# Moving eight projections in among the differences of a pooling mixer, and splitting a normalisation in three

## The chip, the cores and the metric

One Trainium2 chip, eight cores. Every core runs the same program on its own share of the batch: one prompt of 2048 tokens and 16 running sequences of 8 new tokens, 2176 columns of 1024 channels. The metric is the device time of the slowest core in microseconds, the median of several executions. The cores don't talk to each other; each reads all weights.

## The reference, cut to what matters

Two layers. Layer 0 is a causal pooling mixer, layer 1 a spatial-gating mixer, each followed by a squared-ReLU MLP; every sub-layer begins with an RMS norm that is modulated by a shift and a scale from a conditioning vector, and ends with a gated residual. The change lies in layer 0's mixer and in the norm that follows it.

```python
def modulate(x, g, shift, scale):
    return rms_norm(x, g) * (1 + scale) + shift

# pool_mixer: four channel groups of 256, windows 2, 4, 8, 16
mean = (window sum of h over the last w tokens) / min(w, pos + 1)
d = mean - h
y = einsum('blgc,gcd->blgd', d, w_pool) * pool_scale

# trunk
h = modulate(x, norm_g[i, 0], sh1, sc1)
x = x + g1 * mixer(h)
h = modulate(x, norm_g[i, 1], sh2, sc2)
x = x + g2 * channel_mlp(h, mlp_w1[i], mlp_w2[i])
```

## The kernel before

All activations stay on the chip, channels on the partitions: `xT` (the residual stream, fp32) and `hT` (the modulated input, bf16) are eight chunks `dc` of 128 channels by 2176 columns. The columns are worked in five groups: groups 0 to 3 are 512 prompt columns each, group 4 is the 128 sample columns. Weights pass through a ring of six buffers of 1 MB; a buffer's next load is issued from the POOL queue (L267) when `done_piece` is called for the old one.

`S.add` appends an operation to the list of one engine (`pe`, `act`, `dve`, `pool`, `sp`) and derives the semaphore waits from the regions that it reads and writes. So each engine executes its operations in the order in which the program adds them, and an operation that waits holds up all behind it in its own list. No planner reorders anything.

`pool_mixer` runs over the five groups. For each it writes eight differences `dT` on DVE (L543 to L564 for prompt groups: 1 to 4 tensor_tensor operations of 512 columns each, longer windows for later chunks; L572 to L586 for samples). Then it calls `mid_group`, then projects: for each of eight output chunks two matmuls on `dT` (L597) and two on `hT` with the negated weights (L604), into one of three PSUM banks `psB`, followed by the residual on DVE, `add_residual` (L431: `xT += gate * psB`; L437 and L440 for samples). At the end of a group `after_group` takes three weight pieces of the next layer's conditioning ("ada pieces"): each is 32 small matmuls into the one bank `psM` (L295), four evictions on ACT (L302), and the issue of a new weight load.

`norm_group(0, 1, g)` is the norm and modulation between mixer and MLP for one group. Its part `stats` squares the eight chunks on ACT (L350), sums them over the partitions with eight matmuls by a matrix of ones into `psS` (L353), moves the sum on DVE (L358) and makes the reciprocal root on ACT with Ln and Exp (L361, L363). Its part `mod` writes `hT` on DVE (L383, eight times) and adds the shift, here on ACT (L387, eight times). Groups 0, 1 and 2 are normalised inside the mixer, one group late, by `mid_group` of groups 1, 2 and 3; groups 3 and 4 are done at the head of the MLP.

After the mixer the first MLP begins on PE with L459 on group 0.

Of the kernel before, what the change touches and what calls it, by code (L numbers as in the profile page):

```python
# [11 lines left out]
NDC = 8  # L12
# [122 lines left out]
def build_program():  # L135
# [207 lines left out]
    def norm_group(l, k, g, pool_layout=False, final=False, part="all", shift_eng="dve"):  # L343
        vA = k
        vsh = 0 if k == 0 else 3
        for (t0, n) in [GROUPS[g]]:
          if part in ("all", "stats"):
            for dc in range(NDC):
                si = nxt("sq", 5)
                S.add("act", lambda e, si=si, dc=dc, t0=t0, n=n: e.activation(  # L350
                    out=sq[si].ap()[:, 0:n], in_=xT.ap()[:, dc, t0:t0 + n], func=AF.Square),
                    reads=[(("xT", dc), t0, t0 + n)], writes=[(("sq", si), 0, 512)])
                S.add("pe", lambda e, si=si, dc=dc, n=n: e.matmul(  # L353
                    psS.ap()[:, 0:n], ones.ap(), sq[si].ap()[:, 0:n], start=(dc == 0), stop=(dc == NDC - 1)),
                    reads=[(("sq", si), 0, 512), ("ones", 0, 1)], writes=[("psS", 0, 512)])
            ri = nxt("rstd", 2)
            R = rstd[ri].ap()[:, 0:n]
# [157 lines left out]

    def pool_mixer(after_group=None, mid_group=None):
        l = 0
# [7 lines left out]
        dT = [aT[0].ap()[:, i, :] for i in range(4)] + [aT[1].ap()[:, i, :] for i in range(4)]  # L525
        dreg = [[(("aT", 0), i * 512, (i + 1) * 512)] for i in range(4)] + [[(("aT", 1), i * 512, (i + 1) * 512)] for i in range(4)]
        for g, (t0, n) in enumerate(GROUPS):
            for dc in range(NDC):
                gi = dc // 2
                w = 2 ** (gi + 1)  # L530
# [36 lines left out]
                else:  # L567
# [6 lines left out]
                    else:  # L574
# [5 lines left out]
                        while lev < w:  # L580
# [7 lines left out]
                            reads=hreg + [Preg[cur]], writes=dreg[dc])  # L588
            if mid_group is not None:
                mid_group(g)  # L590
            for dcout in range(NDC):
                gi, oc = dcout // 2, dcout % 2
                bi = nxt("B", 3)
                pso = psB[bi].ap()[:, 0:n]
                for cc in range(2):
                    k_ = gi * 2 + cc
                    S.add("pe", lambda e, pso=pso, k_=k_, oc=oc, cc=cc, n=n, g=g: e.matmul(  # L597
                        pso, wv[:, k_, oc * 128:(oc + 1) * 128], dT[k_][:, 0:n],
                        start=(cc == 0), stop=(cc == 1 and g == 4)),
                        reads=[("aux4k", 0, 1)] + dreg[k_], writes=[(("psB", bi), 0, 512)])  # L600
                if g < 4:
                    for cc in range(2):
                        k_ = gi * 2 + cc
                        S.add("pe", lambda e, pso=pso, k_=k_, oc=oc, cc=cc, n=n, t0=t0: e.matmul(  # L604
                            pso, Wn[:, k_, oc * 128:(oc + 1) * 128], hT.ap()[:, k_, 16 + t0:16 + t0 + n],
                            start=False, stop=(cc == 1)),
                            reads=[SCR(8320 + k_ * 512, 8320 + (k_ + 1) * 512), (("hT", k_), 16 + t0, 16 + t0 + n)],
                            writes=[(("psB", bi), 0, 512)])
                add_residual(0, 2, (("psB", bi), 0, 512), pso, dcout, g)
            if after_group is not None:  # L610
# [202 lines left out]
    ada1 = list(range(12))  # L813

    def pm_mid(g):
        if 1 <= g <= 3:
            norm_group(0, 1, g - 1, shift_eng="act")

    def pm_after(g):
        for _ in range(3):  # L820
            if ada1:
                ada_piece(1, ada1.pop(0))
    pool_mixer(after_group=pm_after, mid_group=pm_mid)
    while ada1:
# [90 lines left out]
```

How the kernel before makes its waits and increments, by code:

```python
                def body(eng, ops=self.ops[e], e=e):  # L105
                    waited = {}
                    for op in ops:
                        need = {}
                        for d in op.deps:
                            sem, val = d.sigval
                            k = id(sem)
                            if k not in need or need[k][1] < val:
                                need[k] = (sem, val)
                        for k, (sem, val) in need.items():
                            if waited.get(k, 0) >= val:
                                continue
                            eng.wait_ge(sem, val)
                            waited[k] = val
                        ins = op.emit(eng)
                        if op.stream is not None:
                            ins.then_inc(op.sigval[0], 16)
                        elif op.signal:
                            ins.then_inc(op.sigval[0], 1)
                    if e == "sp":
                        for s, (sem, val) in final.items():
                            if waited.get(id(sem), 0) < val:
                                eng.wait_ge(sem, val)
                        for e2 in ENGS:
                            if e2 != e and ecount[e2] > 0:
                                eng.wait_ge(esem[e2], ecount[e2])
```

## Time and profile before

| | us |
|---|---|
| median of the runs shown (two: 1691.39 and 1693.38) | 1692.38 |
| the profiled execution | 1691.8 |
| span of its slowest core, on which the rows below are | 1690.3 |
| spans of the eight cores | 1682.2 to 1690.3 |
| PE, DVE and ACT busy | 1342.5, 881.2, 596.1 |

The profile shows one execution. Every row of a timeline gives the start in us from the begin of the span, the duration in us (of a run of like instructions together, with their count behind the x), the engine, the line, the operation with its output and inputs, and in square brackets how long the engine stood idle before it and which instruction released it.

### The profile page before, as it was taken

Reading aid. Unit: us, or ns where it says so; the run is one execution under the profiler, and the core shown is the slowest. Engines: PE = TensorE matmul, PEld = TensorE weight load, DVE = VectorE, ACT = ScalarE, POOL = GpSimd, SP = SyncE. Lnnn points to the kernel's source line nnn. Section 1 sums busy time; section 2 is a strip of 40 time slices with the busy share of each in tenths; the row PEclk is TensorE's granted clock in tenths of the full one; section 3 lists DMA queues with packets and bytes.
Section 4 is the critical chain, followed back from the end, with each engine's and each line's share of the span. In section 5 each row is a group of like instructions: output and inputs, shape, how many; then the busy total and the mean of one; then the engine's idle time right before and its main releaser. Section 6 shows DMA issues by size and latency. Waiting matters only on the chain.

```text
span 1690.3 us, 22236 instructions; the slowest of 8 cores (1682.2 to 1690.3 us)
## 1 busy us (share of the span) xinstructions
PE 1342.5 (79%) x7314; PEld 622.6 (37%) x7314; DVE 881.2 (52%) x1695; ACT 596.1 (35%) x1221; POOL 65.1 (4%) x86
## 2 busy tenths in 40 slices
PE   0233666999999999996897967639999999999982
PEld 0111222444444444432333323323444444444431
DVE  0248775544535445448565566446443544444478
ACT  0450534233243343344422505314334333333452
POOL 2010110000000000000000000100000000000000
PEclk9855777999999999998988978769999999999996
DMA  9999984023113113111300000190311311300023
GB/s 202 196 162 143 149 121 63 5 46 50 19 32 51 26 25 51 26 26 26 57 1 1 1 1 13 12 157 1 51 26 26 51 26 26 51 1 1 1 84 128
DMA packets 75055, 90.05 MB, mean 53 GB/s; under 512 B 4400, under 2 KB 57904, under 8 KB 74928
## 3 DMA queue, kind: packets, MB, share of 16 engines
q0 software_dynamic: 58400, 66.30, 27.1%
q1 hardware_dynamic: 16544, 22.33, 4.4%
q8 instruction: 63, 1.03, 0.2%
q14 instruction: 48, 0.39, 0.1%
HBM read 144.36 MB, written 11.01 MB: 92 GB/s over the span
## 4 chain that ended last, share of the span: by engine, by line
PE 65%; DVE 18%; issue 6%; DMA 4%; ACT 4%; another core or an unknown queue 1%; DVEq 1%; POOL 0%; ACTq 0%; SPq 0%; POOLq 0%
PE psB L484 27%; PE psA L459 26%; PE psB L750 4%; DVE hT_sb L383 4%; DMA ring<-w_ada 3%; PE psS L353 2%; DVE scr L437 2%; PE psA L659 1%; PE psA L673 1%; DVE xT_sb L440 1%; DVE hT_sb L391 1%; DMA btile<-bsp_pack 1%; DVE xT_sb L373 1%; DVE psA L740 1%
## 5 line engine op out<-in xcount | busy, mean ns | idle before, releaser
L431 DVE SCALAR_TENSOR_TENSOR xT_sb<-psB,modT,xT_sb 128x512 f32<-128x512 f32 x544 | 406.5, 751 | 362.1 <-PE psB L484 304.8
L484 PE MATMUL psB<-aT,ring 128*128 128x512 bf16 (+1 forms) x2560 | 506.8, 352 | 56.1 <-DVE scr L437 43.1
L459 PE MATMUL psA<-hT_sb,ring 128*128 128x512 bf16 (+1 forms) x2560 | 489.2, 350 | 7.3 <-ACT aT L465 7.3
L465 ACT ACTIVATE aT<-psA 128x512 bf16<-128x512 f32 (+1 forms) x320 | 169.7, 530 | 609.9 <-PE psA L459 609.8
L484 PEld LDWEIGHTS psB<-aT,ring 128*128 128x128 bf16 x2560 | 233.4, 99 | 316.1 <-issue 81.2
L459 PEld LDWEIGHTS psA<-hT_sb,ring 128*128 128x128 bf16 x2560 | 231.0, 98 | 253.3 <-issue 14.9
L467 ACT ACTIVATE aT<-aT 128x512 bf16<-128x512 bf16 (+1 forms) x320 | 181.0, 566 | 30.6 <-ACT aT L465 1.5
L350 ACT ACTIVATE sq<-xT_sb 128x512 bf16<-128x512 f32 (+1 forms) x200 | 95.4, 558 | 113.4 <-PE psS L353 110.0
L353 PE MATMUL psS<-sq,ones 128*128 128x512 bf16 (+1 forms) x200 | 75.8, 434 | 45.2 <-ACT sq L350 36.5
L295 PE MATMUL psM<-siluT,ring 128*128 128x17 bf16 x768 | 23.6, 173 | 99.5 <-DMA ring<-w_ada 77.7
L383 DVE SCALAR_TENSOR_TENSOR hT_sb<-xT_sb,modT,rstd 128x512 bf16<-128x512 f32 x128 | 92.5, 745 | 9.2 <-ACT rstd L363 9.0
L437 DVE TENSOR_TENSOR scr<-psB,modT 128x128 f32<-128x128 f32 x136 | 39.7, 292 | 103.4 <-PE psB L484 91.2
L750 PE MATMUL psB<-aT,ring 128*128 128x512 bf16 (+1 forms) x320 | 79.9, 413 | 9.5 <-DVE aT L742 9.4
L302 ACT ACTIVATE modT<-psM,vecs_sb 128x17 f32<-128x17 f32 x96 | 18.5, 276 | 138.8 <-PE psM L295 138.8
L597 PE MATMUL psB<-aT,aux4k 128*128 128x512 bf16 (+1 forms) x80 | 28.7, 453 | 48.7 <-DVE xT_sb L431 23.3
L358 DVE TENSOR_SCALAR rstd<-psS 128x512 f32<-128x512 f32 (+1 forms) x25 | 15.2, 608 | 92.4 <-PE psS L353 92.4
L659 PE MATMUL psA<-hT_sb,ring 128*128 128x512 bf16 (+1 forms) x272 | 56.7, 365 | 8.0 <-ACT scr L679 8.0
L295 PEld LDWEIGHTS psM<-siluT,ring 128*128 128x128 bf16 x768 | 22.3, 100 | 102.6 <-issue 101.7
L673 PE MATMUL psA<-ring,hT_sb 128*128 128x512 bf16 x176 | 46.1, 409 | 14.4 <-ACT scr L679 14.4
L353 PEld LDWEIGHTS psS<-sq,ones 128*128 128x128 bf16 x200 | 19.9, 101 | 98.6 <-issue 93.9
L267 POOL DMA_DIRECT2D ring<-mlp_w x32 | 26.9, 840 | 742.5 <-PE psA L459 449.3
L750 PEld LDWEIGHTS psB<-aT,ring 128*128 128x128 bf16 x320 | 33.2, 113 | 54.5 <-issue 34.0
(90 smaller groups left out, 705.5 us busy)
## 6 DMA issues: line engine op xcount, KB each, us to landing
ring<-mlp_w POOLq DMA_DIRECT2D x32, 1024.0 KB, 10.2
ring<-w_ada POOLq DMA_DIRECT2D x24, 1024.0 KB, 41.8
xT_sb<-xT SPq DMA_DIRECT2D x4, 2048.0 KB, 40.6
yT<-xT_sb SPq DMA_DIRECT2D x32, 256.0 KB, 2.0
ring<-sgu_w_in POOLq DMA_DIRECT2D x4, 1024.0 KB, 10.1
ring<-sgu_w_out POOLq DMA_DIRECT2D x2, 1024.0 KB, 12.8
hT_sb<-spT POOLq DMA_DIRECT2D x1, 736.0 KB, 82.8
aux4k<-w_pool POOLq DMA_DIRECT2D x1, 512.0 KB, 78.4
```

Source lines behind the costliest of these rows:

```text
L350: S.add("act", lambda e, si=si, dc=dc, t0=t0, n=n: e.activation(out=sq[si].ap()[:, 0:n], in_=xT.ap()[:, dc, t0:t0 + n], func=AF.Square), r ...
L353: S.add("pe", lambda e, si=si, dc=dc, n=n: e.matmul(psS.ap()[:, 0:n], ones.ap(), sq[si].ap()[:, 0:n], start=(dc == 0), stop=(dc == NDC - 1 ...
L383: S.add("dve", lambda e, hs=hs, xs=xs, R=R, dc=dc: e.scalar_tensor_tensor(out=hs, in0=xs, scalar=modT.ap()[:, l, DER[vA], dc, 0:1], in1=R, ...
L431: S.add("dve", lambda e: e.scalar_tensor_tensor(out=xs, in0=ps_ap, scalar=modT.ap()[:, l, DER[kG], dout_c, 0:1], in1=xs, op0=ALU.mult, op1 ...
L437: S.add("dve", lambda e: e.tensor_tensor(out=tmp, in0=ps_ap.rearrange("p (b t) -> p b t", t=8), in1=bc_seq(modT.ap(), l, DER[kG], dout_c), ...
L459: S.add("pe", lambda e, pso=pso, wv=wv, dc=dc, fc=fc, c0=c0, n=n: e.matmul(pso, wv[:, dc, fc * 128:(fc + 1) * 128], hT.ap()[:, dc, c0:c0 + n],
L465: S.add("act", lambda e, av=av, pso=pso: e.activation(out=av, in_=pso, func=AF.Relu), reads=[(("psA", bi), 0, 512)], writes=areg)
L467: S.add("act", lambda e, av=av: e.activation(out=av, in_=av, func=AF.Square), reads=areg, writes=areg)
L484: S.add("pe", lambda e, pso=pso, wv=wv, dc=dc, fc=fc, n=n, ab=ab: e.matmul(pso, wv[:, fc, dc * 128:(dc + 1) * 128], aT[ab].ap()[:, fc, 0:n ...
L659: S.add("pe", lambda e, pso=pso, wv=wv, dc=dc, fc=fc: e.matmul(pso, wv[:, dc, (fc % 4) * 128:(fc % 4 + 1) * 128], hT.ap()[:, dc, c0:c0 + n ...
L673: S.add("pe", lambda e, pso=pso, wv=wv, dc=dc, c0=c0, tt=tt: e.matmul(pso, hT.ap()[:, dc, c0 + tt * 128:c0 + (tt + 1) * 128], wv[:, dc, :] ...
L750: S.add("pe", lambda e, pso=pso, wv=wv, dco=dco, cc=cc, uT=uT: e.matmul(pso, wv[:, cc, (dco % 4) * 128:(dco % 4 + 1) * 128], uT[cc], start ...
```

## The change

It reorders what `pool_mixer` adds, and splits `norm_group`. `stats` gets two halves that can be called alone: `stats_a` (Squares and sums, L350 and L353) and `stats_b` (L358, Ln, Exp). For groups 1 to 3 a new hook `start_group`, ahead of the differences, runs `stats_a` of the group before; `mid_group` runs `stats_b`, and a new hook `late_group`, behind the last residual and ahead of `after_group`, runs `mod`. The projection becomes a function `proj`. In prompt groups, projections 0 and 1 are added ahead of difference 2, projections 2 and 3 ahead of difference 4, 4 and 5 ahead of difference 6, and 6 and 7 behind the last difference and ahead of `mid_group`. A residual is added when two more projections have been added, and the last two follow `mid_group`. Group 4 keeps its differences together and uses the same delay of two. No operation is added or removed, and none changes its engine or its shape.

```diff
@@ -344,7 +344,7 @@
         vA = k
         vsh = 0 if k == 0 else 3
         for (t0, n) in [GROUPS[g]]:
-          if part in ("all", "stats"):
+          if part in ("all", "stats", "stats_a"):
             for dc in range(NDC):
                 si = nxt("sq", 5)
                 S.add("act", lambda e, si=si, dc=dc, t0=t0, n=n: e.activation(
@@ -353,6 +353,7 @@
                 S.add("pe", lambda e, si=si, dc=dc, n=n: e.matmul(
                     psS.ap()[:, 0:n], ones.ap(), sq[si].ap()[:, 0:n], start=(dc == 0), stop=(dc == NDC - 1)),
                     reads=[(("sq", si), 0, 512), ("ones", 0, 1)], writes=[("psS", 0, 512)])
+          if part in ("all", "stats", "stats_b"):
             ri = nxt("rstd", 2)
             R = rstd[ri].ap()[:, 0:n]
             S.add("dve", lambda e, R=R, n=n: e.tensor_scalar(out=R, in0=psS.ap()[:, 0:n], scalar1=float(D * EPS),
@@ -513,7 +514,7 @@
             return []
         return rest_
 
-    def pool_mixer(after_group=None, mid_group=None):
+    def pool_mixer(after_group=None, mid_group=None, start_group=None, late_group=None):
         l = 0
         wv = aux4k.ap().rearrange("p (a b) -> p a b", b=256)
         Pall = [scr_bf[:, 2048 + i * 528: 2048 + (i + 1) * 528] for i in range(4)]
@@ -524,8 +525,37 @@
                   reads=[("aux4k", 0, 1)], writes=[SCR(8320 + k_ * 512, 8320 + (k_ + 1) * 512)])
         dT = [aT[0].ap()[:, i, :] for i in range(4)] + [aT[1].ap()[:, i, :] for i in range(4)]
         dreg = [[(("aT", 0), i * 512, (i + 1) * 512)] for i in range(4)] + [[(("aT", 1), i * 512, (i + 1) * 512)] for i in range(4)]
+        resid_q = []
+
+        def proj(g, t0, n, dcout):
+            gi, oc = dcout // 2, dcout % 2
+            bi = nxt("B", 3)
+            pso = psB[bi].ap()[:, 0:n]
+            for cc in range(2):
+                k_ = gi * 2 + cc
+                S.add("pe", lambda e, pso=pso, k_=k_, oc=oc, cc=cc, n=n, g=g: e.matmul(
+                    pso, wv[:, k_, oc * 128:(oc + 1) * 128], dT[k_][:, 0:n],
+                    start=(cc == 0), stop=(cc == 1 and g == 4)),
+                    reads=[("aux4k", 0, 1)] + dreg[k_], writes=[(("psB", bi), 0, 512)])
+            if g < 4:
+                for cc in range(2):
+                    k_ = gi * 2 + cc
+                    S.add("pe", lambda e, pso=pso, k_=k_, oc=oc, cc=cc, n=n, t0=t0: e.matmul(
+                        pso, Wn[:, k_, oc * 128:(oc + 1) * 128], hT.ap()[:, k_, 16 + t0:16 + t0 + n],
+                        start=False, stop=(cc == 1)),
+                        reads=[SCR(8320 + k_ * 512, 8320 + (k_ + 1) * 512), (("hT", k_), 16 + t0, 16 + t0 + n)],
+                        writes=[(("psB", bi), 0, 512)])
+            return ((("psB", bi), 0, 512), pso, dcout, g)
+
         for g, (t0, n) in enumerate(GROUPS):
+            if start_group is not None:
+                start_group(g)
             for dc in range(NDC):
+                if g < 4 and dc % 2 == 0 and dc >= 2:
+                    for dcout in (dc - 2, dc - 1):
+                        resid_q.append(proj(g, t0, n, dcout))
+                        if len(resid_q) > 2:
+                            add_residual(0, 2, *resid_q.pop(0))
                 gi = dc // 2
                 w = 2 ** (gi + 1)
                 hk = ("hT", dc)
@@ -586,27 +616,24 @@
                         S.add("dve", lambda e, dv=dv, H=H, Pv=Pv, cur=cur, w=w: e.scalar_tensor_tensor(
                             out=dv, in0=H[:, :, 15:23], scalar=-float(w), in1=Pv[cur][:, :, 15:23], op0=ALU.mult, op1=ALU.add),
                             reads=hreg + [Preg[cur]], writes=dreg[dc])
-            if mid_group is not None:
-                mid_group(g)
-            for dcout in range(NDC):
-                gi, oc = dcout // 2, dcout % 2
-                bi = nxt("B", 3)
-                pso = psB[bi].ap()[:, 0:n]
-                for cc in range(2):
-                    k_ = gi * 2 + cc
-                    S.add("pe", lambda e, pso=pso, k_=k_, oc=oc, cc=cc, n=n, g=g: e.matmul(
-                        pso, wv[:, k_, oc * 128:(oc + 1) * 128], dT[k_][:, 0:n],
-                        start=(cc == 0), stop=(cc == 1 and g == 4)),
-                        reads=[("aux4k", 0, 1)] + dreg[k_], writes=[(("psB", bi), 0, 512)])
-                if g < 4:
-                    for cc in range(2):
-                        k_ = gi * 2 + cc
-                        S.add("pe", lambda e, pso=pso, k_=k_, oc=oc, cc=cc, n=n, t0=t0: e.matmul(
-                            pso, Wn[:, k_, oc * 128:(oc + 1) * 128], hT.ap()[:, k_, 16 + t0:16 + t0 + n],
-                            start=False, stop=(cc == 1)),
-                            reads=[SCR(8320 + k_ * 512, 8320 + (k_ + 1) * 512), (("hT", k_), 16 + t0, 16 + t0 + n)],
-                            writes=[(("psB", bi), 0, 512)])
-                add_residual(0, 2, (("psB", bi), 0, 512), pso, dcout, g)
+            if g == 4:
+                if mid_group is not None:
+                    mid_group(g)
+                for dcout in range(NDC):
+                    resid_q.append(proj(g, t0, n, dcout))
+                    if len(resid_q) > 2:
+                        add_residual(0, 2, *resid_q.pop(0))
+            else:
+                for dcout in (6, 7):
+                    resid_q.append(proj(g, t0, n, dcout))
+                    if len(resid_q) > 2:
+                        add_residual(0, 2, *resid_q.pop(0))
+                if mid_group is not None:
+                    mid_group(g)
+            while resid_q:
+                add_residual(0, 2, *resid_q.pop(0))
+            if late_group is not None:
+                late_group(g)
             if after_group is not None:
                 after_group(g)
 
@@ -812,15 +839,23 @@
 
     ada1 = list(range(12))
 
+    def pm_start(g):
+        if 1 <= g <= 3:
+            norm_group(0, 1, g - 1, part="stats_a")
+
     def pm_mid(g):
         if 1 <= g <= 3:
-            norm_group(0, 1, g - 1, shift_eng="act")
+            norm_group(0, 1, g - 1, part="stats_b")
+
+    def pm_late(g):
+        if 1 <= g <= 3:
+            norm_group(0, 1, g - 1, part="mod", shift_eng="act")
 
     def pm_after(g):
         for _ in range(3):
             if ada1:
                 ada_piece(1, ada1.pop(0))
-    pool_mixer(after_group=pm_after, mid_group=pm_mid)
+    pool_mixer(after_group=pm_after, mid_group=pm_mid, start_group=pm_start, late_group=pm_late)
     while ada1:
         ada_piece(1, ada1.pop(0))
     ada_derive_A(1, 0)
```

## Rows read from the trace of the kernel before

**Rows 1.** The page: its header, and the chain by engine.

```profile
span 1690.3 us, 22236 instructions; the slowest of 8 cores (1682.2 to 1690.3 us)
...
PE 65%; DVE 18%; issue 6%; DMA 4%; ACT 4%; another core or an unknown queue 1%; DVEq 1%; POOL 0%; ACTq 0%; SPq 0%; POOLq 0%
```

**Rows 2.** Busy time by stretch: PE, PEld, DVE, ACT, POOL, granted clock, DMA share, GB/s.

```profile
168.20:194.50 26.30, 16.93 (x136) 7.37 (x136) 19.78 (x38) 13.08 (x30) 2.62 (x3) 0.74 1.11 161
194.50:219.50 25.00, 16.25 (x138) 7.24 (x136) 19.93 (x38) 13.09 (x30) 2.62 (x3) 0.80 0.98 138
219.50:245.80 26.30, 16.77 (x139) 7.34 (x136) 19.89 (x38) 13.09 (x30) 2.51 (x3) 0.74 0.87 121
```

**Rows 3.** Timeline of group 0: DVE's first difference, its residuals.

```profile
148.75 0.42 DVE L543 TENSOR_TENSOR aT<-hT_sb 128x512 bf16<-128x512 bf16 x1
...
160.22 2.07 DVE L431 SCALAR_TENSOR_TENSOR xT_sb<-psB,modT,xT_sb 128x512 f32<-128x512 f32 x3
...
165.72 2.48 DVE L431 SCALAR_TENSOR_TENSOR xT_sb<-psB,modT,xT_sb 128x512 f32<-128x512 f32 x3 [0.18 <-PE psB L604]
```

**Rows 4.** Timeline of group 1, first half.

```profile
170.38 0.43 DVE L560 TENSOR_TENSOR aT<-scr 128x512 bf16<-128x512 bf16 x1
...
170.92 0.43 DVE L549 TENSOR_TENSOR scr<-hT_sb 128x527 bf16<-128x527 bf16 x1
...
172.85 4.27 ACT L350 ACTIVATE sq<-xT_sb 128x512 bf16<-128x512 f32 x8
...
173.75 0.43 DVE L549 TENSOR_TENSOR scr<-hT_sb 128x527 bf16<-128x527 bf16 x1
...
176.24 0.43 DVE L549 TENSOR_TENSOR scr<-hT_sb 128x527 bf16<-128x527 bf16 x1 [0.46 <-DVE aT L560]
...
177.65 0.95 PE L597 MATMUL psB<-aT,aux4k 128*128 128x512 bf16 x2
...
178.19 0.68 DVE L358 TENSOR_SCALAR rstd<-psS 128x512 f32<-128x512 f32 x1
...
178.43 0.60 PE L604 MATMUL psB<-hT_sb,scr 128*128 128x512 bf16 x2
```

**Rows 5.** Timeline of group 1, second half.

```profile
180.42 5.39 DVE L383 SCALAR_TENSOR_TENSOR hT_sb<-xT_sb,modT,rstd 128x512 bf16<-128x512 f32 x8 [1.55 <-ACT rstd L363]
...
181.27 5.36 ACT L387 ACTIVATE hT_sb<-hT_sb,modT 128x512 bf16<-128x512 bf16 x8 [0.95 <-DVE hT_sb L383]
...
185.73 2.06 DVE L431 SCALAR_TENSOR_TENSOR xT_sb<-psB,modT,xT_sb 128x512 f32<-128x512 f32 x3
...
187.43 1.06 PE L604 MATMUL psB<-hT_sb,scr 128*128 128x512 bf16 x2
...
192.28 0.59 PE L604 MATMUL psB<-hT_sb,scr 128*128 128x512 bf16 x2
...
193.58 0.96 PE L295 MATMUL psM<-siluT,ring 128*128 128x17 bf16 x32
...
194.63 0.77 ACT L302 ACTIVATE modT<-psM,vecs_sb 128x17 f32<-128x17 f32 x4 [8.01 <-PE psM L295]
```

**Rows 6.** Timeline: Squares of groups 2 and 3, first projection of group 2.

```profile
199.22 4.27 ACT L350 ACTIVATE sq<-xT_sb 128x512 bf16<-128x512 f32 x8
...
204.01 1.06 PE L597 MATMUL psB<-aT,aux4k 128*128 128x512 bf16 x2
...
224.30 4.27 ACT L350 ACTIVATE sq<-xT_sb 128x512 bf16<-128x512 f32 x8
```

**Rows 7.** Timeline: group 4 and the first MLP matmuls.

```profile
245.83 0.38 DVE L572 TENSOR_TENSOR aT<-hT_sb 128x128 bf16<-128x128 bf16 x2
...
250.33 0.75 POOL L267 DMA_DIRECT2D ring<-mlp_w  x1 [1.09 <-PE psB L597]
...
255.50 0.28 DVE L437 TENSOR_TENSOR scr<-psB,modT 128x128 f32<-128x128 f32 x1
...
259.26 9.26 PE L459 MATMUL psA<-hT_sb,ring 128*128 128x512 bf16 x32
```

## The prediction

> **What bounds the kernel now.** I read the page's header and chain first: 1690.3 us of span on the slowest core, the chain mostly PE [rows 1]. The profiled execution itself took 1691.8 us, 1.5 more than its span and 0.6 under the median of 1692.38, so a shift of the span is added to 1691.8 and then moved up by 0.6 for the median. The change touches only the pooling mixer, from 148.75 us (its first difference) to 259.26 us, where PE begins the first MLP [rows 3, 7]. Everything behind that point hangs on PE in the same order as before, so a shift of 259.26 is a shift of the end. The busy shares by stretch show that no engine fills the mixer's three middle groups: DVE works 19.8 of 26.3 us, 19.9 of 25.0 and 19.9 of 26.3, PE 16 to 17, ACT 13 [rows 2]. They are a cycle through DVE, PE and ACT, so I walked the timeline of one group.
>
> Names: d0 to d7 are the differences of the eight channel chunks, p0 to p7 the projections, r0 to r7 their residual updates (L431), m the eight L383 of the previous group's modulation, each followed on ACT by a shift (L387), and "stats" the eight Squares on ACT and the eight L353 matmuls on PE. S is the time at which a group's Squares start: 172.85, 199.22 and 224.30 us [rows 4, 6].
>
> **What the diff moves.** Written out by engine, PE's list keeps its order (ada pieces, stats, p0 to p7), and so does ACT's (ada evictions L302, Squares, Ln, Exp, eight shifts), and no DMA, POOL or SP instruction changes place in its queue. Nothing is added or removed. Only DVE's order differs. Before: d0-d7, L358, m, r0-r7. After: d0-d3, r0 r1, d4 d5, r2 r3, d6 d7, r4 r5, L358, r6 r7, m. Two waits move with it. First, r0 now stands ahead of d4, so DVE can stop for p0 with d4 to d7, L358 and m queued behind. Second, m now comes after r7, so the shifts reach ACT's queue late, and the L302 evictions of the next three ada pieces are queued behind them; PE's next ada piece, the next Squares and the next stats wait for those.
>
> Both waits have rows. d3 ends at 170.8 us, so p0 and p1 have had their inputs for 7 us when p0 starts at 177.65; PE runs it behind the stats [rows 4]. Today d4 to d7, until 178.19, fill that time [rows 4]. Likewise ACT starts group 1's Squares at 172.85, after the twelfth L302, though r7 was done by 168.2 [rows 3, 4]: it takes its list in order.
>
> **One group after the change**, from S, with group 1's durations:
> - p0 starts at S+4.80 (172.85 to 177.65) and its fourth matmul ends at 179.03; r0 follows 0.1 later: S+6.28 [rows 4].
> - r0 and r1: L431 takes 0.83 each in a run of three while PE writes PSUM (2.48 for three), 0.69 while PE stands (2.06 for three) [rows 3, 5]. I take 0.83, because p1, p2 and later p6 run beside most of them: S+7.94.
> - d4 and d5: 170.92 to 173.75, 2.83: S+10.77 [rows 4]. r2 and r3 find their projections done: S+12.43.
> - d6 and d7: 173.75 to 178.19, 4.44, which holds a gap of 0.46 that DVE shows only once in the group; without it 3.98 (eight operations of 0.43 and their spacing). I take 4.3: S+16.73 [rows 4].
> - r4, r5 (1.66) and L358 (0.68 and 0.1 of gap): S+19.18.
> - p6 can start only when d7 is done. At the lower clock two matmuls start 0.85 apart from the next two (1.06 for a pair with its drain), so a projection is 1.71: p6 ends at 18.5, p7 at 20.2 [rows 5]. r6 fits in front, r7 waits 0.3 and ends at S+21.1.
> - Ln and Exp are hidden: they need 1.55 after L358, r6 and r7 take longer. m: 180.42 to 185.73, 5.31: S+26.45. The last shift ends 6.21 after m starts (181.27 + 5.36 against 180.42): S+27.35 [rows 5].
> - The first L302 goes now; from it to the next Squares 4.59 (194.63 to 199.22) [rows 5, 6]: the next S is S+32.0.
>
> Today the distance is 26.37 and 25.08 [rows 4, 6]. **Two periods: 64.0 - 51.45 = +12.55 us.**
>
> **Last group and tail.** DVE starts the sample group's differences at S+26.45 instead of 245.83 - 224.30 = 21.53, and from there to PE's first MLP matmul it is 13.43 in the same order [rows 6, 7]: **+4.9 us**. The ada pieces end at S+31.9 there, before PE needs them out of the way at S+36.1, where the first residual frees a bank.
>
> **Group 0** has neither stats nor m. Its differences take 148.75 to 160.22, eight residuals 6.6, and then r7 waits for p7: with r0 to r3 and a wait of 0.4 for p1 ahead, d7 ends at 163.9, p7 at 167.3, r7 at 168.2. Today r7 ends at 168.20 (165.72 and 2.48) [rows 3]: **no change**. The gain that interleaving could bring here is used up by p6 and p7, which still come after all of DVE's work.
>
> **Moved at no cost:** the six weight issues that the later ada pieces release. Those are for the MLP, the last of them is issued 8.9 us ahead of the first MLP matmul today [rows 7] and some 8.8 ahead after. The modulated columns of groups 0 to 2 are read first by the MLP. If one of those covers failed, PE would stand at the head of the MLP by as much as it came late; nothing here makes it later against that head.
>
> **Sum:** 12.55 + 4.9 = 17.5 us. 1691.8 + 17.5 = 1709.3, and against the median **1710 us**, 1.0% slower. **Bounds of what no row shows directly:** L431 at 0.69 throughout, d6 and d7 at 3.98 and p6, p7 at the higher clock give 1.7 less a group, 1705; p0 as slow as group 2's, whose first pair at 204.01 took 1.06 for 0.95, with 0.1 more at each new hand-over, gives 1 us more a group, 1713. Neither end is below zero, because the chain through the shifts and L302 holds in both. Own range of the forecast: 1705 to 1713.
>
> **The clock and the page on it.** In group 1 the second half of the projections starts at the lower of the two clocks (pairs of 1.06 at 187.43) and comes to 0.59 a pair at 192.28, that is 2.4 GHz, within one unbroken run of matmuls; the middle groups were granted 0.74 to 0.80 [rows 2, 5]. The change breaks that run up: p0 to p3 follow the stats, p4 p5 and p6 p7 stand alone. My sum has p6, p7 at the lower clock and p0 at what group 1 shows. [...]
>
> **Rivals.**
> - **A, not slower: DVE never stops.** If p0 came as soon as d1 is done, each middle group would cost DVE's own work: differences 10.1, L358 0.8, m 5.3, residuals 6.6, 22.8 us; group 0 18.1 and the tail 13.4. The MLP would begin at 148.75 + 18.1 + 68.4 + 13.4 = 248.7, 10.6 earlier: 1682. It decides at p0 of group 1: if that can run ahead of the stats, A holds; behind them, DVE stops. For it: 6 idle us of DVE a group [rows 2]. Against: PE's list still has three ada pieces and the stats ahead of p0, and p0 waits for them today [rows 4]. 0.03.
> - **B, the shifts don't hold up ACT.** If the L302 slipped in while m runs, ada would follow p7 at S+20.2, its eviction 1.05 later (193.58 to 194.63), Squares at S+25.84 [rows 5]: a period as long as today's, and only the tail's 4.9 and 0.2 in the two periods remain: 1698. For it: L302 needs 0.77 for four and depends on no shift. Against: ACT keeps its order at 172.85 [rows 4]. 0.06.
> - **C, all bursts cold.** p0 and p1 at 1.71 each: r1 ends at S+9.14 for 7.94, three times 1.2 more: 1714. For it: group 2's p0 [rows 6]; against: group 1's. 0.08.
> - **D, nothing overlaps within a group.** Should every residual wait for a projection that starts only when DVE has stopped, a group is 4.8 of stats, 13.6 of cold projections, 7.1 of d4 to d7, 0.9, 6.25 of m and shifts and 4.65 of ada: 37.3, or 5.3 more three times over: 1726. Against: three PSUM banks let p2, p3 and then p4, p5 run during d4 to d7. 0.03.
>
> **Numbers.** The forecast has 0.78, C 0.08, B 0.06, A and D 0.03 each; 0.02 is for what no row shows. The range 1697 to 1716 takes in the forecast, C and B. A measurement of this kernel tells about 2% (34 us) from no change; past that lie part of D, half of the rest, and hardly anything on the fast side: faster 0.01, same 0.95, slower 0.04.
>
> **What would show it.** DVE in groups 1 to 3 stands some 8 us ahead of the first L431, released by PE, between d3 and d4; idle time ahead of L383 by Ln and Exp is gone; ACT's L302 follows directly on the last shift, and PE waits there some 7 us for L302 between the first and second ada piece; Squares start 32 us apart; the first MLP matmul is at about 277 us, and from there on the two traces agree. I am wrong if p0 starts ahead of the stats matmuls, if Squares are 26 apart, or if the MLP's own length changes.

## The result, and the profile after

The changed kernel takes 1702.44 us (median of 11 executions) against 1690.96 (10 executions of the kernel before): +11.5 us. Three executions before and one after ran in a slower state, 8 to 14% longer; without them the ratio is 1.0071, 95% interval [1.006, 1.0082], or +12.0 us: slower, by less than 2%. The forecast was 1710, +17.5.

The page's header and its chain by engine, of the kernel after; against [rows 1] only the span has changed, and the shares of the chain hardly:

```profile
span 1700.0 us, 22227 instructions; the slowest of 8 cores (1695.8 to 1700.0 us)
...
PE 65%; DVE 18%; issue 6%; ACT 4%; DMA 3%; another core or an unknown queue 2%; DVEq 1%; POOL 0%; ACTq 0%; SPq 0%; POOLq 0%
```

DVE and ACT do the same work as before, PE too. The time went into waits. The timeline of group 1 and the head of group 2, kernel after, slowest core (its lines stand a little lower in the file: L432 is the residual of L431, L384 the modulation of L383, L536 and L543 the projections of L597 and L604, L573 and L579 additions of the differences, L543 and L549 before, L359 the move of L358):

```profile
174.00 4.27 ACT L350 ACTIVATE sq<-xT_sb 128x512 bf16<-128x512 f32 x8
...
178.79 1.06 PE L536 MATMUL psB<-aT,aux4k 128*128 128x512 bf16 x2
...
180.67 1.61 DVE L432 SCALAR_TENSOR_TENSOR xT_sb<-psB,modT,xT_sb 128x512 f32<-128x512 f32 x2 [8.83 <-PE psB L543]
...
182.20 0.42 DVE L579 TENSOR_TENSOR scr<-hT_sb 128x527 bf16<-128x527 bf16 x1
...
185.01 1.40 DVE L432 SCALAR_TENSOR_TENSOR xT_sb<-psB,modT,xT_sb 128x512 f32<-128x512 f32 x2
...
185.46 0.59 PE L543 MATMUL psB<-hT_sb,scr 128*128 128x512 bf16 x2
...
190.42 1.41 DVE L432 SCALAR_TENSOR_TENSOR xT_sb<-psB,modT,xT_sb 128x512 f32<-128x512 f32 x2
...
191.03 1.06 PE L543 MATMUL psB<-hT_sb,scr 128*128 128x512 bf16 x2
...
191.74 0.68 DVE L359 TENSOR_SCALAR rstd<-psS 128x512 f32<-128x512 f32 x1
...
193.90 0.75 DVE L432 SCALAR_TENSOR_TENSOR xT_sb<-psB,modT,xT_sb 128x512 f32<-128x512 f32 x1 [0.82 <-PE psB L543]
194.57 5.38 DVE L384 SCALAR_TENSOR_TENSOR hT_sb<-xT_sb,modT,rstd 128x512 bf16<-128x512 f32 x8
...
200.67 0.76 ACT L302 ACTIVATE modT<-psM,vecs_sb 128x17 f32<-128x17 f32 x4
...
201.57 1.01 PE L295 MATMUL psM<-siluT,ring 128*128 128x17 bf16 x32 [6.97 <-ACT modT L302]
...
205.34 4.27 ACT L350 ACTIVATE sq<-xT_sb 128x512 bf16<-128x512 f32 x8
...
211.70 1.61 DVE L432 SCALAR_TENSOR_TENSOR xT_sb<-psB,modT,xT_sb 128x512 f32<-128x512 f32 x2 [9.14 <-PE psB L543]
```

Read it against [rows 4, 5]. The first projection (178.79) still follows the start of the Squares (174.00) by 4.79 us. But the first residual follows at once, and in front of it DVE has stood 8.83 us; the difference of chunk 4 starts only at 182.20. The modulation, at 180.42 in the kernel before, is at 194.57, behind the last residual. So the shifts end late on ACT, the first eviction of the ada pieces waits for them until 200.67, and PE stands 6.97 us before its second ada piece. The next Squares are at 205.34: 31.34 us after the last, where [rows 4, 6] have 26.37. Group 2 shows the stop again, 9.14 us.

The waits of DVE by releaser, mixer alone, in us, times and longest. The kernel before:

```profile
DVE xT_sb L431 <- PE psB L604: 9.2, 12, 1.0
DVE hT_sb L383 <- ACT rstd L363: 4.6, 3, 1.5
```

and after:

```profile
DVE xT_sb L432 <- PE psB L543: 30.6, 8, 9.1
```

Before, DVE waited 9.2 us for projections, never over 1.0 at a time, and 4.6 us for the root; after, 30.6 us for projections, up to 9.1 in one stop, and the waits for the root are gone.

Two groups later, in group 3, the last that modulates (compare [rows 7]):

```profile
236.35 4.27 ACT L350 ACTIVATE sq<-xT_sb 128x512 bf16<-128x512 f32 x8
...
262.12 0.38 DVE L602 TENSOR_TENSOR aT<-hT_sb 128x128 bf16<-128x128 bf16 x2
...
275.54 1.91 PE L460 MATMUL psA<-hT_sb,ring 128*128 128x512 bf16 x4
```

The samples' differences start 25.8 us behind the Squares instead of 21.5, and from there to the MLP's first matmul it is 13.4 us, as before.

To free the comparison from the choice of a core I read the same starts on all eight cores of both traces and took means. From DVE's first difference to PE's first MLP matmul ("the mixer") the kernel before takes 110.6 us (110.0 to 111.8), the changed one 124.5 (123.4 to 125.8): **+13.9**. By parts:

| mean of eight cores, us | before | after | | forecast |
|---|---|---|---|---|
| first difference to first Squares (group 0 and its ada pieces) | 24.6 | 23.3 | -1.3 | 0 |
| two periods from Squares to Squares | 51.4 | 61.9 | +10.5 | +12.55 |
| last Squares to the MLP | 34.5 | 39.3 | +4.7 | +4.9 |
| all behind the mixer | 1426.7 | 1424.0 | -2.8 | 0 |

### The profile page after: what moved, and what is told of

Its sections match the earlier page's. It is cut to its first block, busy times and chain, and to the rows that moved or that the text cites. A ratio compares the mean times of both kernels' runs of the same rounds, so it can differ in the third digit from the quotient of the medians.

```text
span 1700.0 us, 22227 instructions; the slowest of 8 cores (1695.8 to 1700.0 us)
## 1 busy us (share of the span) xinstructions
PE 1339.0 (79%) x7314; PEld 622.1 (37%) x7314; DVE 878.9 (52%) x1695; ACT 595.8 (35%) x1221; POOL 65.1 (4%) x86
## 3 DMA queue, kind: packets, MB, share of 16 engines
HBM read 144.36 MB, written 11.01 MB: 91 GB/s over the span
## 4 chain that ended last, share of the span: by engine, by line
PE 65%; DVE 18%; issue 6%; ACT 4%; DMA 3%; another core or an unknown queue 2%; DVEq 1%; POOL 0%; ACTq 0%; SPq 0%; POOLq 0%
PE psB L485 26%; PE psA L460 26%; PE psB L777 4%; DVE hT_sb L384 3%; PE psS L353 3%; DMA ring<-w_ada 2%; PE psA L686 2%; DVE scr L438 2%; PE psA L700 1%; DVE hT_sb L392 1%; DVE xT_sb L374 1%; DVE xT_sb L441 1%; DVE psA L767 1%; DMA btile<-bsp_pack 1%
## 5 line engine op out<-in xcount | busy, mean ns | idle before, releaser
L432 DVE SCALAR_TENSOR_TENSOR xT_sb<-psB,modT,xT_sb 128x512 f32<-128x512 f32 x544 | 406.1, 750 | 381.6 <-PE psB L485 303.0
L468 ACT ACTIVATE aT<-aT 128x512 bf16<-128x512 bf16 (+1 forms) x320 | 181.0, 566 | 30.6 <-ACT aT L466 1.5
L350 ACT ACTIVATE sq<-xT_sb 128x512 bf16<-128x512 f32 (+1 forms) x200 | 95.2, 558 | 110.9 <-PE psS L353 107.6
L353 PE MATMUL psS<-sq,ones 128*128 128x512 bf16 (+1 forms) x200 | 75.1, 433 | 44.9 <-ACT sq L350 36.7
L384 DVE SCALAR_TENSOR_TENSOR hT_sb<-xT_sb,modT,rstd 128x512 bf16<-128x512 f32 x128 | 92.5, 745 | 4.5 <-ACT rstd L364 4.4
L359 DVE TENSOR_SCALAR rstd<-psS 128x512 f32<-128x512 f32 (+1 forms) x25 | 15.2, 607 | 94.8 <-PE psS L353 94.8
L536 PE MATMUL psB<-aT,aux4k 128*128 128x512 bf16 (+1 forms) x80 | 28.0, 428 | 45.6 <-DVE aT L594 23.7
L353 PEld LDWEIGHTS psS<-sq,ones 128*128 128x128 bf16 x200 | 19.9, 101 | 98.4 <-issue 93.7
```

The source lines that it names most:

```text
L353: S.add("pe", lambda e, si=si, dc=dc, n=n: e.matmul(psS.ap()[:, 0:n], ones.ap(), sq[si].ap()[:, 0:n], start=(dc == 0), stop=(dc == NDC - 1 ...
L384: S.add("dve", lambda e, hs=hs, xs=xs, R=R, dc=dc: e.scalar_tensor_tensor(out=hs, in0=xs, scalar=modT.ap()[:, l, DER[vA], dc, 0:1], in1=R, ...
L432: S.add("dve", lambda e: e.scalar_tensor_tensor(out=xs, in0=ps_ap, scalar=modT.ap()[:, l, DER[kG], dout_c, 0:1], in1=xs, op0=ALU.mult, op1 ...
L468: S.add("act", lambda e, av=av: e.activation(out=av, in_=av, func=AF.Square), reads=areg, writes=areg)
```

## The experiments

Theory T is the prediction's: DVE's new order makes two waits, one behind the other: DVE stops for the first projection, which PE runs behind the stats, and PE's ada pieces stop for evictions that stand behind the late shifts on ACT. Rival R: putting the modulation last is the loss, interleaving is free. Rival C: the projections, broken into bursts, run at PE's lower clock. All mixers below are means over eight cores as above; ratios are to executions of the kernel before beside it on the same chip. Line numbers differ by a few from kernel to kernel: L600, L607, L598 and L605 are projections too.

**Each part of the change alone.** First the split without the interleaving:

```diff
@@ pool_mixer
+            if start_group is not None:
+                start_group(g)
             for dc in range(NDC):
...
                 add_residual(0, 2, (("psB", bi), 0, 512), pso, dcout, g)
+            if late_group is not None:
+                late_group(g)
             if after_group is not None:
                 after_group(g)
@@ the hooks (start: stats_a, as in the change)
     def pm_mid(g):
         if 1 <= g <= 3:
-            norm_group(0, 1, g - 1, shift_eng="act")
+            norm_group(0, 1, g - 1, part="stats_b")
+
+    def pm_late(g):
+        if 1 <= g <= 3:
+            norm_group(0, 1, g - 1, part="mod", shift_eng="act")
```

> The kernel before with only the norm split (Squares and sums at the start of a group, root after the differences, modulation behind the last residual); the projections stay behind all eight differences. Theory T (the loss is DVE stopping for the first projection, plus the shifts that hold up ACT): the differences cover the stats again, residuals end some 13.3 us after the Squares start, modulation 18.6, next Squares about 24.2 us apart (before 25 to 26), sample differences at S+18.6 instead of 21.5; about 5.5 us faster than before, 1685 (1682 to 1689). Rival R (putting the modulation behind the residuals is itself the loss, because its shifts stand ahead of the next ada evictions; interleaving is free): as slow as the changed kernel, 1701 to 1704.

Measured: 1684.39, ratio 0.9954 [0.9939, 0.9968], mixer 104.5, 6.1 under the kernel before. The timeline of group 1:

```profile
174.64 4.28 ACT L350 ACTIVATE sq<-xT_sb 128x512 bf16<-128x512 f32 x8
...
180.01 0.68 DVE L359 TENSOR_SCALAR rstd<-psS 128x512 f32<-128x512 f32 x1
...
181.31 6.79 DVE L432 SCALAR_TENSOR_TENSOR xT_sb<-psB,modT,xT_sb 128x512 f32<-128x512 f32 x8 [0.61 <-PE psB L607]
...
188.02 5.38 DVE L384 SCALAR_TENSOR_TENSOR hT_sb<-xT_sb,modT,rstd 128x512 bf16<-128x512 f32 x8
...
195.02 1.01 PE L295 MATMUL psM<-siluT,ring 128*128 128x17 bf16 x32 [6.98 <-ACT modT L302]
...
198.79 4.27 ACT L350 ACTIVATE sq<-xT_sb 128x512 bf16<-128x512 f32 x8
```

All eight residuals run in one piece 6.7 us behind the Squares (181.31), because the differences have covered the stats; the modulation is at S+13.4 and the next Squares at S+24.15. The shifts still hold up PE, but the chain that they close is shorter than before's. R is out: the split with its late modulation is a gain by itself.

Then the interleaving without the split:

```diff
     def pm_mid(g):
         if 1 <= g <= 3:
-            norm_group(0, 1, g - 1, part="stats_b")
+            norm_group(0, 1, g - 1, shift_eng="act")
...
-    pool_mixer(after_group=pm_after, mid_group=pm_mid, start_group=pm_start, late_group=pm_late)
+    pool_mixer(after_group=pm_after, mid_group=pm_mid)
```

> The changed kernel with the norm in one piece again (Squares, sums, root and modulation all in the middle, between residual 5 and residual 6, sums on PE behind projection 7); the projections stay interleaved. Theory T: the first projection now waits only for the ada pieces, but the sums move onto the path behind projection 7: a group takes about 32 us from eviction to eviction, 1 more than the changed kernel, and the last group 2 more; 1706 (1702 to 1710). Rival R (interleaving is free or a gain): near the kernel before, 1688 to 1693.

Measured: 1703.65, ratio 1.0074 [1.0058, 1.009], mixer 122.9. The timeline of group 1:

```profile
173.91 0.75 DVE L432 SCALAR_TENSOR_TENSOR xT_sb<-psB,modT,xT_sb 128x512 f32<-128x512 f32 x1 [3.16 <-PE psB L543]
...
186.86 2.92 PE L353 MATMUL psS<-sq,ones 128*128 128x512 bf16 x8
...
189.89 0.69 DVE L359 TENSOR_SCALAR rstd<-psS 128x512 f32<-128x512 f32 x1 [4.25 <-PE psS L353]
...
192.13 5.39 DVE L384 SCALAR_TENSOR_TENSOR hT_sb<-xT_sb,modT,rstd 128x512 bf16<-128x512 f32 x8 [1.55 <-ACT rstd L364]
...
199.14 1.00 PE L295 MATMUL psM<-siluT,ring 128*128 128x17 bf16 x32 [8.57 <-ACT modT L302]
```

Here `mid_group` stands behind projection 7, so this edit moves PE's list too: the sums (186.86) come behind that projection. DVE's stop for the first projection is only 3.16 us, but it waits 4.25 us for the sums and 1.55 for the root, and PE 8.57 for the first eviction behind the shifts. So the interleaving costs 12.3 us without the split (122.9 against 110.6), by a path of its own. With the split, where PE and ACT keep their order, it costs 20.0 (124.5 against 104.5); that is the comparison that prices it in the changed kernel.

**Each wait taken out.** The stats moved behind projection 3, so that PE reaches the first projection without them:

```diff
-            if start_group is not None:
-                start_group(g)
             for dc in range(NDC):
...
                         if len(resid_q) > 2:
                             add_residual(0, 2, *resid_q.pop(0))
+                if dc == 4 and start_group is not None:
+                    start_group(g)
                 gi = dc // 2
```

> The changed kernel with Squares and sums added behind projection 3 instead of at the start of the group; nothing else moves. Theory T: PE reaches the first projection right behind the ada pieces, 5.3 us earlier in each of groups 1 to 3, DVE's wait ahead of the first residual shrinks from 9 to some 3.7 us, Squares 25.7 apart; three times 5.3 off, 1686.5 (1683 to 1691). Rival C (the loss is PE at its lower clock because the projections are broken into bursts): the bursts are as broken as before, nothing gained, 1701 to 1704.

Measured: 1688.19, ratio 0.9982 [0.9973, 0.9992], mixer 109.8: 14.7 off the changed kernel's. DVE's waits for projections in the mixer,

```profile
DVE xT_sb L432 <- PE psB L543: 15.4, 10, 3.9
```

and the first projection of group 1:

```profile
176.31 1.06 PE L543 MATMUL psB<-hT_sb,scr 128*128 128x512 bf16 x2
```

The longest stop is 3.9 us, for 9.1. The bursts are as broken as in the changed kernel, the first projection runs at the lower clock (1.06 a pair), and the loss is gone: C is out as the main cause.

The other wait, with the ada pieces and the next stats ahead of the modulation:

```diff
-            if start_group is not None:
-                start_group(g)
             for dc in range(NDC):
...
-            if late_group is not None:
-                late_group(g)
             if after_group is not None:
                 after_group(g)
+            if start_group is not None:
+                start_group(g + 1)
+            if late_group is not None:
+                late_group(g)
```

> The changed kernel with the ada pieces and the next group's Squares and sums added ahead of the late modulation, so that the eight shifts stand behind the evictions and the Squares on ACT. Theory T: PE no longer waits 7 us for the eviction behind the shifts, Squares follow 5.7 us earlier, groups 2 and 3 begin their projections 5.7 us earlier; DVE's wait for the first projection falls from 9 to some 3.3 us; two times 5.7 off, 1691 (1688 to 1695). Rival C (lower clock of broken bursts): no gain, 1701 to 1704.

Measured: 1691.06, ratio 1.0004 [0.9994, 1.0015], mixer 111.8: 12.7 off. DVE's waits:

```profile
DVE xT_sb L432 <- PE psB L543: 18.7, 10, 9.0
```

One stop of 9.0 is left, that of group 1, which has no modulation in front of it; those of groups 2 and 3 are 3.0 and 2.5 us.

Only the ada pieces ahead, the stats left at the head of the next group:

```diff
-            if late_group is not None:
-                late_group(g)
             if after_group is not None:
                 after_group(g)
+            if late_group is not None:
+                late_group(g)
```

> The changed kernel with only the ada pieces ahead of the late modulation (Squares and sums stay at the next group's start, so behind the shifts on ACT). Theory T, with ACT's own work counted: the evictions run early, but the eight shifts then stand between them and the Squares, and ACT is busy from the evictions to the Squares without a gap; Squares only 0.5 us earlier a group, 1701.5 (1699 to 1703). Rival W (what costs is only that the evictions wait behind the shifts): Squares 4.5 us earlier in groups 2 and 3, 1693.

Measured: 1700.92, ratio 1.0057 [1.0039, 1.0076], mixer 123.1, 1.4 off the changed kernel's. ACT and PE in group 1:

```profile
192.64 0.78 ACT L302 ACTIVATE modT<-psM,vecs_sb 128x17 f32<-128x17 f32 x4 [0.83 <-PE psM L295]
...
197.29 5.00 ACT L388 ACTIVATE hT_sb<-hT_sb,modT 128x512 bf16<-128x512 bf16 x8
...
202.18 4.26 ACT L350 ACTIVATE sq<-xT_sb 128x512 bf16<-128x512 f32 x8
...
203.06 4.11 PE L353 MATMUL psS<-sq,ones 128*128 128x512 bf16 x8 [6.52 <-ACT sq L350]
```

PE's wait for the evictions is gone, and nothing is won: evictions, shifts and Squares follow each other on ACT without an idle stretch, and PE now stands 6.52 us for the Squares. What the late shifts cost is not the eviction as such: they hold up the Squares, and through them the first projection.

**Both waits out, interleaving kept:** the stats behind projection 3, and the ada pieces ahead of the modulation.

```diff
-            if start_group is not None:
-                start_group(g)
             for dc in range(NDC):
...
+                if dc == 4 and start_group is not None:
+                    start_group(g)
                 gi = dc // 2
...
-            if late_group is not None:
-                late_group(g)
             if after_group is not None:
                 after_group(g)
+            if late_group is not None:
+                late_group(g)
```

> The changed kernel, interleaving kept, with both waits taken out: Squares and sums behind projection 3, and the ada pieces ahead of the late modulation. Theory T: in groups 2 and 3 the ada matmuls run while DVE modulates, the first projection is done when DVE gets to the first residual, so the 9.1 us of DVE's stop go in both; group 1 has no modulation ahead of it and keeps some 3 us of the 8.8. 5.7 + 9.1 + 9.1 = 24 us off the changed kernel, 1678.5 (1675 to 1683); DVE has no wait over 3.5 us in the mixer. Rival C (broken bursts at the lower clock): 1701 to 1704. Rival S (the two savings of the single edits, 14 and 11, don't add up, because DVE's work bounds the group): not under 1684.

Measured: 1679.99, ratio 0.9936 [0.992, 0.9952], mixer 101.6. DVE's waits, then the head of group 2:

```profile
DVE xT_sb L432 <- PE psB L543: 7.8, 9, 3.1
```

```profile
187.92 5.38 DVE L384 SCALAR_TENSOR_TENSOR hT_sb<-xT_sb,modT,rstd 128x512 bf16<-128x512 f32 x8
...
192.71 5.00 ACT L388 ACTIVATE hT_sb<-hT_sb,modT 128x512 bf16<-128x512 bf16 x8
...
194.16 0.63 PE L536 MATMUL psB<-aT,aux4k 128*128 128x512 bf16 x1 [2.20 <-DVE aT L573]
...
195.84 0.74 DVE L432 SCALAR_TENSOR_TENSOR xT_sb<-psB,modT,xT_sb 128x512 f32<-128x512 f32 x1
```

While DVE modulates (187.92) PE does the ada pieces; then it waits for the first two differences itself (2.20 us) and runs the first projection (194.16) beside the next two, so the first residual (195.84) has no wait in front of it. The Squares are late, and nobody needs them before the root. The longest stop is 3.1 us, in group 1. The savings of the single edits were 14.7 and 1.4, and together they save 22.9, because the swap pays only when the first projection no longer stands behind the Squares' sums. It beats both kernels, by 10 and by 22 us.

**The same for the split alone:** ada pieces and next Squares ahead of the modulation, projections in one piece.

```diff
@@ against the split alone
-            if start_group is not None:
-                start_group(g)
             for dc in range(NDC):
...
                 add_residual(0, 2, (("psB", bi), 0, 512), pso, dcout, g)
-            if late_group is not None:
-                late_group(g)
             if after_group is not None:
                 after_group(g)
+            if start_group is not None:
+                start_group(g + 1)
+            if late_group is not None:
+                late_group(g)
```

> The split without the interleaving, and the ada pieces and next Squares ahead of the late modulation. Theory T: nothing but DVE's own work is left in a group, 22.9 us from first residual to first residual for 24.0 with the split alone; 2.5 us less than the split alone in the mixer, about 1682 (1679 to 1686). Rival: the split alone was already held by something else than the shifts, 1684 to 1685.

Measured: 1685.15, ratio 0.9964 [0.995, 0.9977], mixer 104.0, only 0.5 under the split alone. My number was a miss; the rival's held. Group 2:

```profile
204.12 2.06 DVE L432 SCALAR_TENSOR_TENSOR xT_sb<-psB,modT,xT_sb 128x512 f32<-128x512 f32 x3
...
205.01 1.01 PE L598 MATMUL psB<-aT,aux4k 128*128 128x512 bf16 x2 [4.12 <-DVE xT_sb L432]
...
205.81 1.06 PE L605 MATMUL psB<-hT_sb,scr 128*128 128x512 bf16 x2
...
211.95 5.38 DVE L384 SCALAR_TENSOR_TENSOR hT_sb<-xT_sb,modT,rstd 128x512 bf16<-128x512 f32 x8
```

The first three projections are now done long before the residuals and fill the three banks; PE waits 4.12 us, the fourth projection starts cold (1.06 a pair), and the residuals take 7.8 us to the modulation (204.12 to 211.95) where they took 6.7 in one piece with the split alone (181.31 to 188.02). So the shifts no longer bound the group, and PE's projections did.

**The 2 us that the mixer does not explain.** The mixer lost 13.9 us, the whole 11.5 by the medians and 12.0 by the ratio. In the two traces one other stage differs, the spatial-gating mixer, whose code is the same: from its first to its last matmul of the v half 270.6 us before and 267.8 after. To see whether a later start alone does that, additions into unused scratch ahead of the mixer, in the kernel before, 26 and then 13:

```diff
+        for _ in range(26):
+            S.add("dve", lambda e: e.tensor_tensor(out=Pall[2][:, 1:528], in0=hT.ap()[:, 0, 1:528],
+                                                   in1=hT.ap()[:, 0, 0:527], op=ALU.add),
+                  reads=[(("hT", 0), 0, 528)], writes=[Pregall[2]])
         for g, (t0, n) in enumerate(GROUPS):
```

> The kernel before with 26 extra additions of 527 columns on DVE into unused scratch ahead of the mixer's first difference (26 by 0.53 us = 13.8 us); nothing else changes, and the result stays the same. It moves the start of everything behind by about what the change moved the MLP. Theory P (the spatial-gating stage is shorter in the changed kernel only because it starts at another time): that stage takes 267 to 269 us on most cores for 270.6 in the mean before, and the whole is 10 to 13 us over the kernel before, 1701 to 1704. Rival (the change itself shortened it, say by the order of weight loads): 270.6 as before and the whole 13.8 over, 1705.

Measured: 1704.37, ratio 1.0078 [1.0061, 1.0094], mixer 110.4, gating stage 269.3 (268.0 to 270.4). A start as late as after the change takes 1.3 us off that stage, not 2.8. The whole is 14.2 over by the medians; its interval, 10 to 16, holds both numbers.

> The kernel before with 13 extra additions on DVE ahead of the mixer, 6.9 us. If the start time of the spatial-gating stage set its length, a shift by half would give a length of its own on most cores (one of the three clusters at 267, 269 and 271.5 us); if not, a mixture of the clusters as in the kernel before. Whole: 1695 to 1698.

Measured once: 1694.53 beside 1691.02 of the kernel before; mixer 110.2, gating stage 270.2, on all cores 269.9 to 270.4.

Both kernels a second time, without an edit:

> The kernel before, unchanged, for a second trace. Open: the mixer's 13.9 us of loss is not the 11.5 us of the medians; the spatial-gating stage was 2.8 us shorter in the trace of after than in that of before, with the same code. If that stage's length is a property of the kernel and its start time, its mean over the cores is again 270 to 271; if it differs from execution to execution of one kernel, anything from 267 to 271, and the 2.4 us between mixer and medians can't be put down to the change. Mixer 110 to 111 either way.

Measured once: 1691.52; mixer 110.6, gating stage 270.4.

> The changed kernel, unchanged, for a second trace. A property of the kernel: the spatial-gating stage 267 to 268.5 in the mean over the cores, mixer 124 to 125; from execution to execution: 267 to 271.

Measured once: 1704.60; mixer 124.5, gating stage 268.2. So the stage's length belongs to the kernel and repeats, 270.5 and 268.0 in the mean of two traces, and that 2.5 is about the difference between the mixer's loss and the whole's.

## Why the prediction was right

**Which engine's order changes, and which waits follow** held. Squares, first projection and ada pieces kept their order; DVE stopped 8.8 and 9.1 us where "some 8" was forecast, PE 6.97 where "some 7" was; the waits for the root went.

**One group, step by step**, from S, forecast and measured in group 1: first residual 6.28 and 6.67; difference 4 from 7.94 and 8.20; residual 2 at 10.77 and 11.01; difference 6 at 12.43 and 12.33; residual 4 at 16.73 and 16.42; modulation at 21.1 and 20.57; first eviction 27.35 and 26.67; next Squares 32.0 and 31.34. The first residual came 0.39 late, because the first projection was slower than the 0.95 and 0.60 a pair of group 1 before (its first pair took 1.06, 178.79). What follows it took 1.05 less than forecast.

Mis-sized were above all the residuals, taken at 0.83 throughout. I had read [rows 3, 5] as DVE taking 0.83 while PE writes PSUM and 0.69 while it stands. That reading was wrong: the pair at 185.01 takes 1.40 while PE is in the middle of projections 4 and 5 (185.46). A single residual takes 0.75 either way. Where the projections are done, the next one starts 0.66 later; where they are not, it waits for PE, which needs 0.86 for the four matmuls of a projection, as in the split alone, whose eight residuals are 6.79 long, seven times 0.86 and 0.75. Its projections 1 and 2 end with these pairs, 0.86 apart:

```profile
181.47 0.59 PE L607 MATMUL psB<-hT_sb,scr 128*128 128x512 bf16 x2
...
182.33 0.59 PE L607 MATMUL psB<-hT_sb,scr 128*128 128x512 bf16 x2
```

So pairs whose projections are done take 1.40, which my lower bound had, and the first pair, which follows its projections, 1.61. The root's move (191.74) holds up the next residual by 0.60 and not 0.79. Over the two periods, in the mean of the cores, the sum came out 2 us too high (12.55 for 10.5).

**Group 0** was the one step that failed. I had the residuals at 0.83 and both p6 and p7 at the lower clock, and so no gain:

```profile
151.00 0.42 DVE L573 TENSOR_TENSOR aT<-hT_sb 128x512 bf16<-128x512 bf16 x1
...
156.79 0.59 PE L536 MATMUL psB<-aT,aux4k 128*128 128x512 bf16 x2
...
168.48 0.75 DVE L432 SCALAR_TENSOR_TENSOR xT_sb<-psB,modT,xT_sb 128x512 f32<-128x512 f32 x1 [0.79 <-PE psB L543]
```

From 156.79 (a pair in 0.59) to the end of p6 PE was at the higher clock; only p7 fell to the lower. The last residual ended 18.23 us after the first difference (168.48 and 0.75), for 19.45 before: 1.2 us won, in the only stretch of the mixer that got shorter. About 0.5 of it are the residuals and 0.7 is p6's clock.

**The tail**: 4.7 for 4.9.

**The clock**: two periods of the kernel after, busy time by engine, then the granted clock:

```profile
174.00:205.34 31.34, 16.60 (x136) 7.15 (x136) 19.49 (x37) 12.96 (x31) 2.81 (x4) 0.72 1.03 151
205.34:236.35 31.01, 16.31 (x136) 7.04 (x136) 19.50 (x37) 12.97 (x32) 2.51 (x4) 0.72 0.73 103
```

The grant is 0.72 where [rows 2] have 0.74 to 0.80, but PE's matmuls took no longer for it: 16.60 and 16.31 us, for 16.93 and 16.25 in the first two stretches of [rows 2]. Bursts differ. p4 and p5 run at 2.4 GHz (0.59 a pair at 185.46) though PE had stood idle about a microsecond in front of p4; in p6, where PE stood idle for 1.6 us, did one matmul and stood for another 1.8, the clock fell to 1.2 GHz (1.06 at 191.03). The Trainium skill ("TensorE: Matmul & The Clock Gate", "HAM oscillation — how this bites in real kernels") describes bursts of matmuls with waits for a DMA between them that are longer than the bursts, and there each burst starts cold. The trace agrees for p6 of this group; in front of p4 the wait is shorter than the 1.7 us of work behind it, and the clock stayed. In group 0, though, p6 kept the higher clock behind two waits of 1.9 us. Rival C, p0 and p1 both cold, had the second residual end at S+9.14; it ended at S+8.28 (180.67 and 1.61), forecast 7.94: p0 was cold, p1 was not.

**Rivals.** A (DVE never stops) was rightly refused for this order: the stats stood ahead of p0. With stats and ada pieces moved (both waits out) the mixer comes to 101.6 us, 1.7 from A's 99.9 (110.5 less 10.6). B needed the evictions to run early; the swap puts them there, and ACT's own work takes the place of the wait. D did not happen: p4 and p5 ran beside residuals 2 and 3 and the next difference, and were done before residual 4.

**What I left out**: I held everything behind the mixer to be fixed. It is 2.5 us shorter. That, the 2 us of the periods and the 1.3 of group 0 are about the 6 us by which the forecast was too high.

## What to carry to other kernels

Interleaving on one engine is worth only as much as the order of the engine that feeds it: before a consumer is moved forward in an in-order list, look at what its producer has in front of the result it needs, here some 5 us of Squares and sums, and move that too. Of two waits in series, taking out one alone may win nothing: in the swap ACT's next work slipped into its place, and with the other wait out as well the same edit paid. The test that pays is each half of a change alone: here the split won 6 us in the mixer, and the interleaving on top of it cost 20.

## What the runs showed of the hardware

The spatial-gating stage, the same code on the same data, has a length that differs between the two kernels and repeated in a second trace of each. One core of the kernel before and one of the kernel after over that stage: busy time by engine, then the granted clock.

```profile
805.60:1077.80 272.20, 227.02 (x979) 92.38 (x977) 161.82 (x299) 88.22 (x203) 9.64 (x17) 0.86 0.05 11
```

```profile
818.00:1085.00 267.00, 222.45 (x978) 91.25 (x977) 161.84 (x299) 88.34 (x203) 9.68 (x17) 0.88 0.05 12
```

PE spends 227.0 and 222.5 us on about the same matmuls, at grants of 0.86 and 0.88. Over all traces the cores fall near 267, between 268 and 270.5, and between 271 and 272.5 us. Moving the start alone changes it (270.5, 270.2 and 269.3 for no, 7 and 14 us of delay) and with 7 us it made all cores agree within 0.5 us, but it did not give the changed kernel's 268.0. Nor does the start alone set it: with the stats behind projection 3 the stage begins at 805.6 us in the mean, as in the kernel before (805.8), and takes 267.0 (266.5 to 267.2). What sets it stays open.
